# Chunked RWKV-7 recurrence: tokens of K and V stacked with those of B and U, two heads per transpose, decay on the finished state

## The diff under test

B and K of a chunk lie side by side (`KBa`), so that one matmul with 128 stationary columns gives G and H of one head stacked on the partitions (`gram`, now per direction; 16 matmuls in all where there were 32). V's rows lie in the half of a tile whose other half receives U (`VU`), K's rows in the half beside B's (`KB`). S and the second part of Y are then one product with 128 rows of contraction where they were two with 64. V, and K with B, are turned by whole 128x128 transposes, eight for each chunk, without the decay. The decay is multiplied onto the finished state by GpSimd (`decayed`), which S now passes after VectorE's add. ScalarE copies the rows of V and U into their halves and G's part into a new tile `N0` (`removal`). GpSimd makes the six level masks with one operation each over both directions and takes over `begun` from VectorE. A matmul of `small` now says by `place` which bank and half it writes.

```diff
--- before.py
+++ after.py
-        Ba = [at(A_Z + (4 + d) * 2048, CC, NTOK) for d in range(2)]
-        Ka = [at(A_Z + (6 + d) * 2048, CC, NTOK) for d in range(2)]
+
+        KBa = [at(A_Z + (4 + 2 * d) * 2048, CC, NCH * 2 * CH).rearrange("p c (n k t) -> p c n k t", k=2, t=CH)
+               for d in range(2)]
+        Ka, Ba = [KBa[d][:, :, :, d] for d in range(2)], [KBa[d][:, :, :, 1 - d] for d in range(2)]
 
...
+
+        def stacked(w):
+
+            first_ = next(at_chunk)
+            for _ in range(2 * w // CH - 1):
+                next(at_chunk)
+            return at(first_, 2, 2 * CC * w)
+
+        GH = [stacked(2 * CH) for _ in range(3)]
+        GHT = [[t[:, d].rearrange("p (h c a b) -> p h c a b", h=2, c=CC, a=2) for d in range(2)] for t in GH]
+        KBs, VUs = stacked(CH), stacked(CH)
+        KB, VU = ([t[:, d].rearrange("p (c h k) -> p c h k", c=CC, h=2) for d in range(2)] for t in (KBs, VUs))
+        XT = [both() for _ in range(2)]
         MT = [both() for _ in range(N_MT)]
-        X, XI, T1, RHS, UU, S, SW, DW = (both() for _ in range(8))
+        N0, X, XI, T1, RHS, S, SP = (both() for _ in range(7))
+
...
                         t0 = chunk_of(d, n) * CH
-                        return arrays[d][r, cc, t0:t0 + CH]
+                        return arrays[d][halves[h], cc, t0:t0 + CH]
                     return get
 
-                def gram(nm, n):
-
-                    banks.take(pe, (nm, l, n), P_OUT)
+                def gram(n, d):
+
+                    key = "GH", l, n, d
+                    banks.take(pe, key, P_OUT)
                     for cc in range(CC):
-                        for d in range(2):
-                            t0 = chunk_of(d, n) * CH
-                            c0 = cc * NTOK + t0
-                            for h in range(2):
-                                r = halves[h]
-                                src = (Ba if nm == "G" else Ka)[d][r, cc, t0:t0 + CH]
-                                to = psum[P_OUT + d][halves[(h + d) % 2], cc * P:(cc + 1) * P]
-                                if with_y(l, n):
-                                    ins = mm(to.rearrange("p (a b) -> p a b", a=2), src, zr[r, d::2, c0:c0 + CH],
-                                             start=(cc == 0), stop=True, skip_group_check=True)
-                                else:
-                                    ins = mm(to[:, 0:CH], src, zr[r, d, c0:c0 + CH], start=(cc == 0), stop=True,
-                                             skip_group_check=True)
-                    banks.fill(ins, (nm, l, n))
-
-                def turned(nm, n, to):
-
-                    if nm == "VT":
-                        src, by = [vT, vT], lambda d, cc, r: idc[r, :]
-                    else:
-                        src, by = (Ba if nm == "BT" else Ka), of(DW)
-                        pe.wait_ge(ev("dw_ready"), STEPS * l + n + 1)
-                    small((nm, l, n), tokens(src, n), by, to)
+                        c0 = cc * NTOK + chunk_of(d, n) * CH
+                        for h in range(2):
+                            r = halves[h]
+                            to = psum[P_OUT + h][:, cc * P:(cc + 1) * P].rearrange("p (a b) -> p a b", a=2)
+                            kb = KBa[d][r, cc, chunk_of(d, n)].rearrange("p k t -> p (k t)")
+                            if with_y(l, n):
+                                ins = mm(to, kb, zr[r, d::2, c0:c0 + CH], start=(cc == 0), stop=True,
+                                         skip_group_check=True)
+                            else:
+                                ins = mm(to[:, 0], kb, zr[r, d, c0:c0 + CH], start=(cc == 0), stop=True,
+                                         skip_group_check=True)
+                    banks.fill(ins, key)
+
+                def values_turned(n):
+
+                    banks.take(pe, ("VT", l, n), P_SEQ)
+                    for d in range(2):
+                        t0 = chunk_of(d, n) // 2 * P
+                        for cc in range(CC):
+                            ins = nc.tensor.transpose(psum[P_SEQ + d][:, cc * P:(cc + 1) * P], vT[:, cc, t0:t0 + P],
+                                                      ident)
+                    banks.fill(ins, ("VT", l, n))
+
+                def keys_turned(n):
+
+                    banks.take(pe, ("KB", l, n), P_OUT)
+                    for d in range(2):
+                        for cc in range(CC):
+                            ins = nc.tensor.transpose(psum[P_OUT + d][:, cc * P:(cc + 1) * P],
+                                                      KBa[d][:, cc, chunk_of(d, n)].rearrange("p k t -> p (k t)"),
+                                                      ident)
+                    banks.fill(ins, ("KB", l, n))
 
                 def level(b, n):
 
                     pe.wait_ge(ev("mt_ready"), mt_no(l, n, b) + 1)
                     pe.wait_ge(ev("x_ready"), (LEVELS - 1) * (STEPS * l + n) + b)
-                    small(("T", l, n, b), of(MT[mt_no(l, n, b) % N_MT]), of(X), P_T)
+                    small(("T", l, n, b), of(MT[mt_no(l, n, b) % N_MT]), of(X), P_T, crossed)
 
                 def doubled(b, n):
...
+                              ).then_inc(ev("straight"), 1)
                     if inv:
                         doubled(1, n + 1)
                     if seq_:
                         banks.released(pe, ("VT", l, n))
-                        banks.released(pe, ("H", l, n))
                         if n > 0:
                             after_straight(n, 0)
-                        small(("R", l, n), half(AZAK[m], 0), of(VT[m]), P_SEQ, begin=n == 0)
+                        small(("R", l, n), lambda d, cc, h: GHT[n % 3][d][halves[d], h, cc, 0, :],
+                              lambda d, cc, h: VU[d][halves[d], cc, h, :], P_SEQ, straight, begin=n == 0)
                     if pre:
-                        gram("G", n + 2)
+                        gram(n + 2, 0)
                     if inv:
                         level(2, n + 1)
                     if seq_:
                         banks.released(pe, ("R", l, n))
                         banks.released(pe, ("XT", l, n, LEVELS - 1))
-                        small(("U", l, n), of(XT[m]), of(RHS), P_SEQ)
+                        small(("U", l, n), of(XT[m]), of(RHS), P_SEQ, to_stack)
                     if inv:
                         doubled(2, n + 1)
+                    if pre:
+                        gram(n + 2, 1)
                     if y and n > 0:
-                        small(("Y", l, n), of(S), tokens(Ra, n), P_OUT, end=False, cross=False)
+                        small(("Y", l, n), of(S), tokens(Ra, n), P_OUT, straight, end=False
+                              ).then_inc(ev("straight"), 1)
                     if inv:
                         level(3, n + 1)
+                    if seq_:
+                        banks.released(pe, ("U", l, n))
                     if seq_ and n < STEPS - 1:
-                        banks.released(pe, ("U", l, n))
-                        banks.released(pe, ("BT", l, n))
-                        banks.released(pe, ("KT", l, n))
-                        small(("S", l, n), of(KT[m]), of(VT[m]), P_SEQ, end=False)
-                        small(("S", l, n), of(BT[m]), of(UU), P_SEQ, begin=False)
-                    if inv:
-                        doubled(3, n + 1)
+                        banks.released(pe, ("KB", l, n))
+                        small(("S", l, n), lambda d, cc, h: KB[d][:, cc, h, :], lambda d, cc, h: VU[d][:, cc, h, :],
+                              P_SEQ, straight)
                     if y:
                         if n > 0:
                             after_straight(n, 1)
-                        small(("Y", l, n), of(VT[m]), half(AZAK[m], 1), P_OUT, begin=n == 0, end=False)
-                        banks.released(pe, ("U", l, n))
-                        small(("Y", l, n), of(UU), half(NTAB[n % 3], 1), P_OUT, begin=False)
+                        small(("Y", l, n), lambda d, cc, h: VU[d][:, cc, h, :],
+                              lambda d, cc, h: GHT[n % 3][d][:, h, cc, 1, :], P_OUT, straight, begin=n == 0)
                     if inv:
+                        doubled(3, n + 1)
                         level(4, n + 1)
-                        turned("VT", n + 1, P_SEQ)
+                        values_turned(n + 1)
                         doubled(4, n + 1)
-                        gram("H", n + 1)
                         level(5, n + 1)
-                        turned("BT", n + 1, P_SEQ)
+                        keys_turned(n + 1)
                         doubled(5, n + 1)
-                        turned("KT", n + 1, P_OUT)
                 banks.released(pe, ("Y", l, STEPS - 1))
 
...
+                def rows_of_u(n):
+
+                    bank = banks.see(act, ("U", l, n))
+                    for d in range(2):
+                        r = halves[1 - d]
+                        ins = f_(VU[d][r].rearrange("p c h k -> p h c k"),
```

(165 more changed lines are left out.)

10 lines of the change are left out of this document (4 added, 6 removed).

## The program it belongs to

```python
def step(s, inp):                       # one token, per head
    r_t, w_t, k_t, v_t, kk_t, a_t = inp
    sa = jnp.einsum("bhvk,bhk->bhv", s, -kk_t)
    s = (s * w_t[:, :, None, :] + sa[..., None] * (kk_t * a_t)[:, :, None, :]
         + v_t[..., None] * k_t[:, :, None, :])
    return s, jnp.einsum("bhvk,bhk->bhv", s, r_t)
```

## Baseline

| what | before |
|---|---|
| time, median of 3 (lowest, highest) | 2467.38 us (2461.44, 2472.18) |
| profiled execution, its own time | 2468.93 us |
| its span in the trace | 2467.1 us |
| granted TensorE clock, mean | 0.97 |
| PE busy | 2259.4 us (92%), 20263 matmul records |
| DVE, ACT, POOL busy | 1599.8, 1245.6, 182.8 us |
| matmul of `small` (L873), busy, all | 174.3 us in the largest group, x7808 |
| DVE add of one level (L2000), mean | 689 ns |
| the two DVE transposes of one doubling (L2007, L2008), means | 448 and 407 ns |
| ACT copy of a 128x512 bank (L1290), mean, in 400 to 550 us | 597 ns |
| POOL level mask, one direction (L2382), mean, in 400 to 550 us | 740 ns |

### Its profile

How to read it: one execution, slowest core, us unless ns; L and a number is a source line. 1 busy time by engine, 2 the same in 40 slices (tenths; PEclk the granted TensorE clock), 3 DMA queues, 4 the chain that set the end, 5 groups by cost and what they waited for, 6 DMA issues and landing times.

```text
span 2467.1 us, 48897 instructions
## 1 busy us (share of the span) xinstructions
PE 2259.4 (92%) x20263; PEld 1716.5 (70%) x20263; DVE 1599.8 (65%) x1887; ACT 1245.6 (50%) x1476; POOL 182.8 (7%) x270
## 2 busy tenths in 40 slices
PE   5999866798999999999677989999999999999997
PEld 3446356654888786556566668888888888888886
DVE  3574565524333323584565379898989898989897
ACT  3441444403222223442454267777777777777774
POOL 0000054300000000000453000000000000000000
PEclk9999989998999999999789989999999999999998
DMA  8122700053233225221000759999999999999997
GB/s 303 53 86 69 273 3 4 22 205 103 87 102 103 86 79 218 85 74 64 3 21 5 293 201 367 340 363 341 372 342 365 336 372 342 369 337 368 344 365 258
DMA packets 234875, 500.80 MB, mean 203 GB/s; under 512 B 9446, under 2 KB 78332, under 8 KB 227676
## 3 DMA queue, kind: packets, MB, share of 16 engines
q1 hardware_dynamic: 232544, 484.24, 54.8%
q10 hardware_dynamic: 2172, 14.20, 1.5%
HBM read 492.12 MB, written 6.29 MB: 202 GB/s over the span
## 4 chain that ended last, share of the span: by engine, by line
PE 87%; DVE 4%; issue 4%; POOL 2%; ACT 1%; DMA 1%; ACTq 0%; DVEq 0%; POOLq 0%
PE ps L591 18%; PE ps L592 17%; PE ps L593 17%; PE ps L680 11%; PE ps L584 7%; PE ps L873 7%; PE ps L619 2%; POOL tail L2382 1%; PE ps L1156 1%; DVE tail L2000 1%; PE ps L909 1%; PE ps L1199 1%; PE ps L1006 1%; PE ps L1165 1%; PE ps L1058 1%
## 5 line engine op out<-in xcount | busy, mean ns | idle before, releaser
L2278 DVE TENSOR_TENSOR weight_parts<-front,weight_parts 128x2048 fp32r<-128x2048 f32 x336 | 768.1, 2290 | 101.5 <-ACT weight_parts L1633 97.6
L1633 ACT ACTIVATE weight_parts<-front 128x2048 fp32r<-128x2048 f32 x336 | 643.6, 1920 | 252.5 <-PE ps L593 252.4
L591 PE MATMUL ps<-weight_parts,token_parts 128*128 128x512 f32 x1344 | 533.1, 397 | 1.9 <-issue 1.9
L592 PE MATMUL ps<-weight_parts,token_parts 128*128 128x512 f32 x1344 | 524.7, 390 | 0.0
L593 PE MATMUL ps<-weight_parts,token_parts 128*128 128x512 f32 x1344 | 524.7, 390 | 0.0
L591 PEld LDWEIGHTS ps<-weight_parts,token_parts 128*128 128x128 f32 x1344 | 253.0, 188 | 56.3 <-DVE weight_parts L2278 4.6
L593 PEld LDWEIGHTS ps<-weight_parts,token_parts 128*128 128x128 f32 x1344 | 252.8, 188 | 54.8
L680 PE MATMUL ps<-front,tail 128*128 128x512 f32 (+3 forms) x704 | 281.7, 556 | 6.5 <-ACT front L1365 4.4
L592 PEld LDWEIGHTS ps<-weight_parts,token_parts 128*128 128x128 f32 x1344 | 253.2, 188 | 49.2
L873 PE MATMUL ps<-tail 64*64 64x64 f32 x7808 | 174.3, 233 | 88.9 <-issue 47.2
L680 PEld LDWEIGHTS ps<-front,tail 128*128 128x128 f32 (+1 forms) x704 | 132.3, 190 | 146.9 <-issue 138.9
(11 more groups left out here) (264 smaller groups left out, 2355.5 us busy)
## 6 DMA issues: line engine op xcount, KB each, us to landing
front<-in_exp_w SPq DMA_DIRECT2D x345, 1024.0 KB, 6.9
tail<-in_ffn_w SPq DMA_DIRECT2D x30, 1024.0 KB, 5.1
tail<-in_ada_w SPq DMA_DIRECT2D x27, 1024.0 KB, 8.6
tail<-in_w_in SPq DMA_DIRECT2D x24, 1024.0 KB, 5.1
front<-in_ada_w SPq DMA_DIRECT2D x21, 1024.0 KB, 12.0
tail<-in_w_out SPq DMA_DIRECT2D x8, 1024.0 KB, 5.7
parked_x<-front ACTq DMA_DIRECT2D x2, 2048.0 KB, 11.0
front<-parked_x ACTq DMA_DIRECT2D x2, 2048.0 KB, 8.9
```

What stands on the lines that cost most here:

```text
L591: mm(view, a_hi, b_hi, start=start, stop=False)
L592: mm(view, a_lo, b_hi, start=False, stop=False)
L1633: f_(whi[k % PARTS], at(A_RING2 + (k % RING2) * SLOT2, SLOT2), ACT.Copy).then_inc(cnt["act"].sem, 1)
L2278: ins = v.tensor_tensor(wlo[k % PARTS], at(A_RING2 + (k % RING2) * SLOT2, SLOT2), whi[k % PARTS], ALU.subtract)
```

## Expected

It took TensorE's instruction pace, 3.9 us for 126 matmul records, to bound the chunk stage: 2,368 records fewer save 73 us, less 20 us for other limits, about 52 us gained, so 2415 us, range 2388 to 2446.

## On the chip

About level: a run takes 0.49% less time than it did.

| | before | after |
|---|---|---|
| median, 8 runs each (lowest to highest) | 2467.1 us (2460.59 to 2472.18) | 2455.38 us (2451.74 to 2459.64) |
| ratio, 95% interval | | 0.9951 (0.9936 to 0.9965) |
| span of the profiled execution | 2467.1 us | 2450.0 us |
| chunk stage, first gram to last product, layers 0 and 1 | 183.1 and 173.3 us | 176.5 and 169.3 us |
| full step in layer 0 (four steps, from one first turn of X to the next) | 22.6 us | 20.7 us |

The change gains 11.7 us, half a per cent. I had forecast 52 us. The stage itself is 10.6 us shorter; the rest of the difference of the two spans lies outside it (the second stage begins 12.7 us earlier after the change, of which the first one explains 6.5). The two spans are of one execution each, and the executions of one kernel lie up to 12 us apart, so the medians count.

What follows compares the result with a forecast made beforehand.

Steps and rivals of the forecast that it cites:

- TensorE gets its instructions in portions, 126 records every 3.9 us, and that bounds the stage: Chunk stage: TensorE's matmul records arrive at a fixed pace, which gives 178 and 167 us for the two layers.
- 2,368 records fewer: Chunk stage, both layers: 8,800 matmul records for 11,168, from fewer `small` batches and gram records, less at most 512 new transposes.
- 73 us at this pace: Chunk stage: the time that 2,368 fewer records save at 3.9 us for 126, before other limits.
- Another 20 us for new waits and longer matmuls: Inversion's chain: GH's second half, 2 us more ScalarE copies per step and longer matmuls; 20 us given back.
- The inversion's chain is 15 to 16 us a step, against 17 us at the new pace: Each inverting step: two batches, VectorE's add and transposes, 3 us a level, 15 to 16 us in all.
- The strongest way to the other side: Chunk stage: three new waits add 1.5 us each to 16 steps, against 23 us gained: 2480 us; slower 0.04.

## Afterwards

### Why the prediction was wrong

The prediction had the right direction and a size more than four times too large: 52 us forecast, 11.7 us measured (2467.1 to 2455.4 us), outside its range. It counted the matmul records that the change saves in the chunk stage, priced them by the pace at which TensorE gets its instructions, 3.9 us for 126 records, and took 20 us off for other limits.

- **"TensorE gets its instructions in portions, 126 records every 3.9 us, and that bounds the stage": right for the full steps of the kernel before.** A full step (one with every product in it) has 736 records there and takes 22.6 us, 3.9 us for 126. With 126 more short records in a step it took 26.0 us, 3.8 us for 126. Blocks of instructions arrived every 3.8 us in 350 to 450 us, 26 with and 26 without these extra records. The extra records cost 51 us in the kernel before and 28 us in the kernel after. The forecast called the pace an inference, and these runs bear it out. It took the stages for 178 and 167 us long, as the pace says for their records; from the first gram on they are 183.1 and 173.3 us. The starts, 5.4 and 4.8 us up to the first turn of X, are not held by the pace.
- **"2,368 records fewer": close.** It was 2,624, as a transpose of 128x128 makes one record and not two.
- **"73 us at this pace": the step that failed first.** It priced every record saved as if all steps stayed bound by the pace. With 2,368 records left out of the kernel before, and every wait of the old order kept, the kernel took 38 us less and not 73. In the seven full steps with Y 26.4 us came of the 34.7 at the pace (18.4 us a step in layer 0, where their 576 records need 17.8 us); in the rest of the two stages, the first and last steps and those without Y, 7.4 us came of 38.6. Four steps without Y in layer 1 took 75.6 us before and 76.8 us with 512 records fewer. Part of this shortfall is the clock: that kernel had 113 us of its stages at the lower level (1.2 GHz) and the kernel before 58 us, for which I estimate some 12 us, from 0.44 us more for a batch. The rest met the leaving out of these records in the old order; how much of it is the order of waits alone, no run shows.
- **"Another 20 us for new waits and longer matmuls": the second step that failed.** Its terms were named and their size was not. From 38 us to 11.7 us, 26 us went to the change itself. 12 us of them are the order of the work: with level 3 ahead of Y's first product, doubling 3 ahead of Y's second, and ScalarE's copy of K and B behind its copies of doubling 5, the kernel took 2443.7 us. About 7 us are the two starts of the stage, read from the traces: from the first gram to the first turn of X it takes 8.7 and 8.3 us after, 5.4 and 4.8 us before, since both halves of the gram now go one behind the other over VectorE, ScalarE's copy and GpSimd to `begun`, the sum that X starts from. Some 7 us stay open, and more if the clock of the run with fewer matmuls is allowed for; no run isolates them.
- **"The inversion's chain is 15 to 16 us a step, against 17 us at the new pace": right for the bare chain, wrong as the length of a step.** Where nothing comes between, VectorE's adds of two levels are 3.3 us apart in the kernel after (398.44 and 401.73 us) and 2.2 us across the turn of X, 15.4 us for five levels. But Y's bank, the two halves of the gram on VectorE and ScalarE's copies stand in the same fixed order, and the step takes 20.7 us.
- **What the merged products give TensorE.** They save records and hardly any time of their own. A product with 128 rows took 1.15 us for 32 records, two with 64 rows 1.16 us for 64. A turn by eight transposes took 1.09 us where a batch of 64x64 products took 0.69 us; it stands for one such batch with V and for two with K and B. TensorE was busy 70.6 of 100 us in layer 0's stage before and 76.1 after, that is 16.0 us and 15.7 us of a step of 22.6 and 20.7 us. The change took away idle time, and other waits took part of its place.
- **The strongest way to the other side** (GpSimd's decay, ScalarE's `removal` and Y behind the second gram, 1.5 us each a step) was right in one of three. Y behind the second gram holds up level 3: its input is there at 411.15 us, and it comes behind a product that waits until 412.79 us. The decay ends at 401.05 us in the same step and the product that needs it begins at 403.63 us; ScalarE had been idle for 4.47 us when it copied doubling 3 behind `removal`. Neither was in the path there.

The main cause of the measured outcome: the full steps of the kernel before were bound by the rate at which TensorE got its instructions, and 2,624 records fewer lifted that bound from 22.6 us a step to 17.3 us, but the steps stopped at 20.7 us on the in-order exchange between TensorE, VectorE and ScalarE. Three moves in that order alone bring them to 18.9 us and the kernel to 2443.7 us. Outside the full steps with Y the two stages gained nothing: they took 199.8 us before and 201.6 us after.

### What to carry to other kernels

Before a saving is priced by a rate (instructions, bytes, columns), work out for each kind of step, the first and the last ones too, what remains when the rate is no limit at all, by adding up the exchange between the engines in their fixed order with everything else that stands in it. Where a kernel is made of very short matmuls, look for idle times called "issue" that return after the same number of instructions, and for blocks of the instruction queue at the same distance: then records count, and a matmul that replaces two can pay even if it takes as long as both. When such a bound is lifted, order the work again, and try the moves in front of the critical product together, as two of them alone gave 3 and 4 us here, within the noise, and all three 12 us.

### What the runs showed of the hardware

- TensorE can be held by its supply of instructions. In the kernel before and in its padded form one block of some 252 weight loads and matmuls took 3.8 to 3.9 us, though the matmuls of such a block can run in 2.1 us (128 records in 2.09 us in the chain of the kernel before, and then 1.81 us idle). The Trainium skill, "Runtime: NRT & Kernel Launch", section "Instruction fetch mechanics", says that fetching is hidden because instructions are dispatched more slowly than they are filled. That isn't so here, and the measurement decides. Why a block takes this long, no run here shows.
- A wait is put down to the engine that signalled last, whether or not it was waited for. Of the 32.7 us that the matmuls of `small` waited for GpSimd's masks by name, 16.0 us ended with a transpose of VectorE and with no mask, and by the order in the code those masks had been made a step before. The 12.0 us at the starts of the two stages were real.
- A batch of 32 records took 0.69 us at full clock and 1.13 us at the lower level, in the kernel after the change.
